# Mixer outputs 8 to 15 begun with chunks 0 to 3 and their half sums kept in SBUF, with the first 13 weight units unsplit

## The chip, the cores and the metric

One Trainium2 chip, all 8 NeuronCores, one program on each with its own 256 of the 2048 tokens. The metric is the device time in microseconds of the slowest core. The kernel before takes 320.55 us (median of 3 runs, 320.29 to 321.08).

## The reference

One decoder layer on x (2048 tokens, width 1024), all in float32. `ada_w` times silu(c) gives six vectors of 1024: shift, scale and gate for each of two sub-layers.

```python
h = rmsnorm(x, ln_mix_g) * (1.0 + sc1) + sh1
b_gate, c_gate, xh = split(h @ w_in, 3)                       # 1024 -> 3 x 1024
x = x + gt1 * ((b_gate * causal_dwconv(c_gate * xh, w_conv)) @ w_out)   # 3 taps
h = rmsnorm(x, ln_ffn_g) * (1.0 + sc2) + sh2
u, g = split(h @ w_up, 2)                                     # 1024 -> 2 x 2816
x = x + gt2 * ((silu(causal_dwconv(u, w_conv)) * g) @ w_down)
```

## The kernel before

Activations lie transposed: 128 of the 1024 features on the partitions (a *chunk* k, 8 of them, `NK`), the core's 256 tokens and a halo of 2 to 4 as columns. A weight *unit* is a 128 x 1024 block of eight 128 x 128 tiles (512 KB). There are 98: units 0 to 23 (`U_IN`) for the mixer's 24 outputs, 24 to 31 (`U_OUT`) for its output product, from 32 on (`U_UP`) the up products, then the down products. The 48 `ada` blocks, also 512 KB each, are multiplied on VectorE with silu(c) and summed (`add_up`, L615): blocks 0 to 15 give scale and shift of chunks 0 to 7 for the first norm, 16 to 23 the first gate, 24 to 39 scale and shift of the second norm, 40 to 47 the second gate.

**Precision.** A product in float32 of the whole width is computed from split operands: ScalarE rounds a unit to `w_hi` (`split`, L433), VectorE takes the rest as `w_lo` (L677), likewise h_hi (L470) and h_lo (L651), and TensorE adds hi*hi, hi*lo and lo*hi (`product`, L881, L884, L885). Units in `RAW_UNITS` (before: 6, 7, 8, 17, 20, 22) are multiplied unsplit in float32, which runs as two passes (`raw_product`, L893).

**Units 0 to 7** are laid out by chunk: unit k holds the eight tiles of chunk k for mixer outputs 0 to 7, so TensorE can begin as soon as chunk 0 of h is there, and sums eight outputs in the eight PSUM banks at once. The units from 8 on hold all chunks of one output each. Output o goes to bank o % 8. Three outputs belong together, in the order c (3k), x (3k+1), b (3k+2): ScalarE copies c out (`copy_c`, L489, L490), VectorE multiplies m = x * c (`make_m`, L683), ScalarE scales it with one tap (`tap_m`, L498), VectorE adds the two other taps and multiplies with b (`make_y`: L691, L694, L698), then y_hi (ScalarE, L502) and y_lo (VectorE, L702). These free the banks for outputs o + 8.

**Queues.** Everything is written out by hand, per engine, in steps. SP issues all loads in one queue, in a fixed order: units 0 to 7 with two `ada` blocks ahead of each, then one unit after the other with at most one `ada` block between (`ada_step` sets after which); a ring of 7 raw units and of 8 `ada` blocks makes it wait for their users. ScalarE and VectorE run through *steps* s: in step s they do what output s - 1 allows (`mixer_step`), splits of about unit s + 4 (`splits_at`), and one `ada` block (`ada_step(j) == s`). All engines are in order, so whatever stands behind a wait waits too. In step 8 (`TILES`) ScalarE and VectorE handle the first three c, m and y.

**After the mixer** come the output products (x1 = x + gate * ..., L709), the sum of squares of the second norm (L907), and the first six up outputs, which use x1 * scale without the norm (v_hi L507, v_lo L715) and two columns for the shift (`make_v_shift_hi` L475 from L456 and L458, `make_v_shift_lo` L721). Their last unit thus needs shift 7, from `ada` block 39. Then h of the second norm (L660, L481, L670), and the other up and down products.

Of the kernel before, what the change touches and what calls it, by code (L numbers as in the profile page):

```python
# [19 lines left out]
ALU = mybir.AluOpType  # L20
# [24 lines left out]
DMA_SCRATCH = 8192  # L45
# [34 lines left out]
RAW_UNITS = (NK - 2, NK - 1, NK, 17, 20, 22)  # L80
# [32 lines left out]

def mixer_step(o):
    return max(TILES - 1, o) + 1
# [42 lines left out]
LEAD = 3  # L158

def ada_step(j):
# [19 lines left out]
def build_program():  # L181
# [12 lines left out]
    with ExitStack() as ctx:  # L194
# [6 lines left out]
        RAW, SPLIT, ADA = 7, 6, 8  # L201
        Y_RING, Z_RING, H_RING, SQ_RING = 4, 5, 3, 3
# [30 lines left out]
        gate = sb("gate", [P, 2, NK])  # L233
        ps = ctx.enter_context(nc.psum_tensor("ps", [P, BANKS, 512], F32))
# [58 lines left out]
        x_loaded = [sem(f"x_loaded{i}") for i in range(2)]  # L293
# [18 lines left out]
        chunk_done = sem("chunk_done")  # L312

# [47 lines left out]
        def _(sp):  # L361
            sp.dma_start(c_row, c_in).then_inc(c_loaded, 16)
            for i in range(2):
                ks = slice(i * NK // 2, (i + 1) * NK // 2)
                sp.dma_start(x[:, ks, :], x_in[:, ks, :]).then_inc(x_loaded[i], 16)
# [14 lines left out]
            for k in range(NK):  # L380
                load_ada(2 * k)
                load_ada(2 * k + 1)
                if k == 0:
                    sp.dma_start(cols[:], cols_in).then_inc(const_loaded, 16)
                load_weights(k)
            j = 2 * NK
            for n in range(NK, UNITS):
                load_weights(n)
                while j < len(ADA_BLOCKS) and ada_step(j) <= max(n, NK + LEAD) - LEAD:
                    load_ada(j)  # L390
                    j += 1
# [6 lines left out]
        def _(pool):  # L398
# [12 lines left out]

            for stage in range(2):
# [3 lines left out]
        def _(act):  # L416
            def square_pair(i):
                act.wait_ge(x_loaded[i // 2], 16)
# [16 lines left out]
            def copy_rstd(stage):  # L435
# [5 lines left out]
                act.activation(rstd[:, 0:n], ps[:, RSTD, 0:n], ACT.Copy).then_inc(rstd_copied, 1)  # L441

# [94 lines left out]
            for i in range(NK // 2):  # L537
# [3 lines left out]
            split(0)  # L541
            act.wait_ge(bias_made, 1)
            for k in range(NK):
                make_scale(0, k)
                if k > 0 and k not in RAW_UNITS:
                    split(k)
                make_shift(0, k)
                if k == 0:
                    copy_rstd(0)
                make_first_h(k)  # L550
                make_first_h_hi(k)
            for s in range(TILES, LAST_STEP):
                if s == TILES:
                    copy_c(0)
                    tap_m(0)
                    copy_c(1)
                    tap_m(1)
                    split(NK + 1)
                    copy_c(2)
                    tap_m(2)  # L560
                    for n in splits_at(s)[1:]:
                        split(n)
                for k in range(NK):
                    if mixer_step(3 * k) == s > TILES:
                        copy_c(k)
                for f in range(NF):
# [23 lines left out]
                if s > TILES:  # L590
# [7 lines left out]
                for k in range(NK):  # L598
                    if mixer_step(3 * k + 1) == s > TILES:
# [9 lines left out]
        def _(dve):  # L609
# [75 lines left out]
            def make_y(k):  # L685
# [12 lines left out]
                dve.tensor_tensor(y(k), ps[:, (3 * k + 2) % BANKS, 0:N2], y(k), ALU.mult).then_inc(y_made, 1)  # L698
# [75 lines left out]
            take_mean(0)  # L774
# [5 lines left out]
            dve.tensor_scalar(halo_bias[:], cols[:, v:v + NK], cols[:, V_MASK:V_MASK + 1], None, ALU.mult).then_inc(bias_made, 1)  # L780
            dve.wait_ge(cond_made, 1)
            for k in range(NK):
                add_up(2 * k)
                add_up(2 * k + 1)
                if k == 0:
                    split(0)
                    make_xr(0)
                if k + 1 < NK:
# [332 lines left out]
```

## Time and profile before

| | |
|---|---|
| device time, median of 3 runs | 320.55 us (320.29 to 321.08) |
| device time of the profiled execution | 322.13 us |
| its span, slowest core (core 4) | 320.6 us |
| spans of the 8 cores | 318.8 to 320.6 us |
| busy: TensorE, VectorE, ScalarE, GpSimd | 302.1, 242.5, 166.9, 3.9 us |
| instructions | 7024 |
| moved | 79.20 MB, mean 247 GB/s |

The device time holds some 1.5 us around the span. In the views PE is TensorE's matmul, PEld its weight load, DVE VectorE, ACT ScalarE, POOL GpSimd, SP the engine that issues the transfers; "busy" of PE counts pipelined matmuls. Cores 3 and 4 had a mean granted TensorE clock of 0.995, the others 1.000.

### The profile page before, as it was taken

The page shows a single profiled execution, that of the slowest core. Times are in us where ns is not written, and L with a number is a line of the kernel's source. Part 1 is how long each engine was busy: PE and PEld are TensorE (multiplying, and loading weights), DVE is VectorE, ACT ScalarE, POOL GpSimd, SP SyncE. Part 2 cuts the span into 40 slices and gives each one's busy share as a digit, 9 for nine tenths or more (in the row PEclk, how much of TensorE's full clock was granted, in tenths as well). Part 3 has the DMA queues.
Part 4 walks back from the last instruction along what each step waited for, and adds up shares of the span by engine and source line. Part 5 has one row for each costly group of instructions (what it writes and reads, how often), then busy time and mean ns, then how long its engine had stood idle before and what let it go on. Part 6 is the DMA issues. An engine that isn't in the chain of part 4 may idle for free.

```text
span 320.6 us, 7024 instructions; the slowest of 8 cores (318.8 to 320.6 us)
## 1 busy us (share of the span) xinstructions
PE 302.1 (94%) x2440; PEld 293.2 (91%) x2440; DVE 242.5 (76%) x410; ACT 166.9 (52%) x296; POOL 3.9 (1%) x10
## 2 busy tenths in 40 slices
PE   6887679999999999989999999999999999999996
PEld 3787668899999899989899999999999999999996
DVE  0689984889996999899779999977877774445510
ACT  2545545464435577767577766736465563333300
POOL 1200000000000000000000000000000000000000
PEclk9979999999999999999999999999999999999999
DMA  6999999999999999997638888976686677754000
GB/s 166 298 316 337 337 329 309 318 317 334 321 331 327 319 327 331 323 303 209 208 131 242 236 255 263 303 237 241 199 285 190 206 203 221 221 190 131 31 24 17
DMA packets 22645, 79.20 MB, mean 247 GB/s; under 512 B 2513, under 2 KB 3665, under 8 KB 22610
## 3 DMA queue, kind: packets, MB, share of 16 engines
q1 hardware_dynamic: 22610, 78.75, 77.3%
q8 instruction: 20, 0.33, 0.4%
q14 instruction: 15, 0.12, 0.2%
HBM read 77.69 MB, written 1.05 MB: 246 GB/s over the span
## 4 chain that ended last, share of the span: by engine, by line
PE 68%; DVE 10%; issue 8%; DMA 5%; ACT 5%; SPq 2%; DVEq 0%; ACTq 0%
PE ps L881 21%; PE ps L885 21%; PE ps L884 21%; PE ps L893 6%; DMA raw<-weights 5%; DVE ada L615 4%; DVE w_lo L677 3%; ACT w_hi L433 1%; SPq L378 1%; DVE h_lo L670 1%; DVE x L709 1%; ACT shift L458 1%; DVE h L660 1%; ACT sq L465 1%; ACT h_hi L470 1%
## 5 line engine op out<-in xcount | busy, mean ns | idle before, releaser
L881 PE MATMUL ps<-h_hi,w_hi 128*128 128x258 f32 (+2 forms) x448 | 126.8, 283 | 8.6 <-DVE h_lo L651 7.2
L885 PE MATMUL ps<-h_hi,w_lo 128*128 128x258 f32 (+2 forms) x448 | 125.5, 280 | 0.0
L884 PE MATMUL ps<-h_lo,w_hi 128*128 128x258 f32 (+2 forms) x448 | 125.1, 279 | 0.0
L433 ACT ACTIVATE w_hi<-raw 128x1024 fp32r<-128x1024 f32 x92 | 96.5, 1053 | 35.5 <-PE ps L881 25.3
L677 DVE TENSOR_TENSOR w_lo<-raw,w_hi 128x1024 fp32r<-128x1024 f32 x92 | 111.1, 1219 | 3.0 <-ACT w_hi L433 2.7
L881 PEld LDWEIGHTS ps<-h_hi,w_hi 128*128 128x128 f32 x448 | 84.4, 188 | 10.6 <-issue 10.5
L884 PEld LDWEIGHTS ps<-h_lo,w_hi 128*128 128x128 f32 x448 | 84.4, 188 | 0.1
L885 PEld LDWEIGHTS ps<-h_hi,w_lo 128*128 128x128 f32 x448 | 84.3, 188 | 0.0
L881 PE MATMUL ps<-mid_hi,w_hi 128*128 128x256 f32 (+2 forms) x288 | 80.9, 281 | 1.8 <-DVE mid_lo L721 1.0
L884 PE MATMUL ps<-mid_lo,w_hi 128*128 128x256 f32 (+2 forms) x288 | 80.0, 278 | 0.0
L885 PE MATMUL ps<-mid_hi,w_lo 128*128 128x256 f32 (+2 forms) x288 | 80.0, 278 | 0.0
L615 DVE SCALAR_TENSOR_TENSOR ada<-ada,cond 128x1024 f32<-128x1024 f32 x48 | 57.9, 1218 | 1.0 <-DMA ada<-ada_t 1.0
L881 PEld LDWEIGHTS ps<-mid_hi,w_hi 128*128 128x128 f32 x288 | 54.1, 188 | 2.2 <-issue 2.2
L884 PEld LDWEIGHTS ps<-mid_lo,w_hi 128*128 128x128 f32 x288 | 54.1, 188 | 0.0
L885 PEld LDWEIGHTS ps<-mid_hi,w_lo 128*128 128x128 f32 x288 | 54.1, 188 | 0.0
L768 DVE SCALAR_TENSOR_TENSOR work<-ps,gate,x 128x256 f32<-128x256 f32 x8 | 3.9, 484 | 33.9 <-PE ps L885 33.9
L527 ACT ACTIVATE work<-ps,cols_sb 128x256 f32<-128x256 f32 x19 | 8.9, 467 | 23.4 <-PE ps L885 23.4
L742 DVE SCALAR_TENSOR_TENSOR work<-ps,cols_sb,work 128x256 f32<-128x256 f32 x19 | 9.1, 481 | 9.1 <-ACT work L527 8.9
L448 ACT ACTIVATE scale<-mod_sum,scale_bias,cols_sb 128x1 f32<-128x1 f32 x16 | 6.2, 384 | 17.6 <-DVE ada L615 17.6
L531 ACT ACTIVATE work<-work 128x256 f32<-128x256 f32 x22 | 9.2, 419 | 9.7 <-DVE work L745 9.4
L893 PE MATMUL ps<-more_h,raw 128*128 128x260 f32 (+1 forms) x48 | 11.6, 385 | 0.3 <-ACT more_h L465 0.3
L871 PEld LDWEIGHTS ps<-ones 128*128 128x128 f32 x62 | 10.2, 258 | 1.5 <-issue 1.5
(82 smaller groups left out, 208.4 us busy)
## 6 DMA issues: line engine op xcount, KB each, us to landing
raw<-weights SPq DMA_DIRECT2D x98, 512.0 KB, 6.4
ada<-ada_t SPq DMA_DIRECT2D x48, 512.0 KB, 15.2
x<-x_t SPq DMA_DIRECT2D x2, 520.0 KB, 5.5
out_t<-work SPq DMA_DIRECT2D x8, 128.0 KB, 3.3
cols_sb<-cols SPq DMA_DIRECT2D x1, 77.5 KB, 9.6
work<-c_row SPq DMA_DIRECT2D x1, 4.0 KB
```

What stands on the lines that cost most here:

```text
L433: act.activation(row_of(w_hi_rows, n), raw[:, n % RAW, :], ACT.Copy).then_inc(w_hi_made, 1)
L448: act.activation(scale[:, stage, k:k + 1], mod_sum[:, v:v + 1], ACT.Identity, scale=cols[:, gain:gain + 1], bias=scale_bias[:, stage, k:k ...
L527: act.activation(z(f), u[:, HALO:N2], ACT.Copy, scale=cols[:, tap:tap + 1]).then_inc(u_tapped, 1)
L531: act.activation(z(f), z(f), ACT.Silu).then_inc(silu_made, 1)
L615: dve.scalar_tensor_tensor(out=block_of, in0=block_of, scalar=1.0, in1=cond[:], op0=ALU.mult, op1=ALU.mult, accum_out=mod_sum[:, v * NK + ...
L677: dve.tensor_tensor(row_of(w_lo_rows, n), raw[:, n % RAW, :], row_of(w_hi_rows, n).bitcast(F32), ALU.subtract).then_inc(w_lo_made, 1)
L742: dve.scalar_tensor_tensor(out=z(f), in0=u[:, 1:1 + OWN], scalar=tap(1), in1=z(f), op0=ALU.mult, op1=ALU.add).then_inc(u_tap1, 1)
L871: pe.matmul(ps[:, SUMS - 1, 0:P], ones[:], ones[:], start=True, stop=True)
L881: first = pe.matmul(out_cols, hi, v_hi, start=start, stop=False)
L884: pe.matmul(out_cols, hi, v_lo, start=False, stop=False)
L885: op = pe.matmul(out_cols, lo, v_hi, start=False, stop=stop)
L893: return pe.matmul(ps[:, o % BANKS, 0:cut.stop - cut.start], raw[:, n % RAW, tile * P:(tile + 1) * P], h_in(k)[:, cut], start=k == 0, stop ...
```

## The change

With `EARLY` = 4 and `CHUNKED` = 12, the first 16 mixer outputs are laid out anew. Units 0 to 3 hold chunks 0 to 3 for outputs 8 to 15, units 4 to 11 chunks 0 to 7 for outputs 0 to 7, and each of units 12 to 15 chunks 4 to 7 of two of the outputs 8 to 15 (`PER_UNIT` = 2). TensorE sums units 0 to 3 in the eight banks, ScalarE copies the half sums to a new SBUF tile `partial` (`save_half`), TensorE computes outputs 0 to 7 in the same banks, and as each bank is freed ScalarE copies its half sum back (`restore_half`), and units 12 to 15 add to it. Units 0 to 12 are raw. All products of the mixer now take 260 columns, also the b outputs (258 before), and y reads them from column `HALO`.

Around it: x is loaded in four pieces and squared as they land, and `cols` comes ahead of the `ada` blocks; the silu of c stands between the second and third square; ScalarE does one Silu on a constant at the start, GpSimd one power; TensorE's warm-up is 11 + 5 + 3 products instead of 14 + 9 + 8. `ada` blocks 8 to 15 are loaded behind units 5, 7, 8 and 9. The scratch for DMA descriptors in SBUF falls from 8192 to 2048 bytes, and makes room for `partial`.

```diff
-RAW_UNITS = (NK - 2, NK - 1, NK, 17, 20, 22)
+EARLY = NK // 2
+CHUNKED = EARLY + NK
+PER_UNIT = TILES // (NK - EARLY)
+RAW_UNITS = (*range(CHUNKED + 1), 17, 20, 22)
...
+def mixer_unit(o):
+    return max(CHUNKED - 1, o if o >= 2 * TILES else CHUNKED + (o - TILES) // PER_UNIT)
 def mixer_step(o):
-    return max(TILES - 1, o) + 1
+    return mixer_unit(o) + 1
...
 def split_until(s):
-    if s < TILES:
-        return NK + 1
-    return min(UNITS, s + 4 + (s > TILES))
+    if s < CHUNKED:
+        return CHUNKED + 3
+    return min(UNITS, s + 4 + (s > CHUNKED))
...
     if j < 5 * NK:
-        return TILES + 2 + (j - 2 * NK) * (U_UP + 1 - TILES - 2) // (3 * NK - 1)
+        return CHUNKED + (j - 2 * NK) * (U_UP + 1 - CHUNKED) // (3 * NK - 1)
...
-            for k in range(NK):
+            for k in range(EARLY):
                 load_ada(2 * k)
                 load_ada(2 * k + 1)
...
                 load_weights(k)
+            for n in range(EARLY, CHUNKED):
+                load_weights(n)
+                if n in MORE_ADA_BEHIND:
+                    k = EARLY + MORE_ADA_BEHIND.index(n)
+                    load_ada(2 * k)
+                    load_ada(2 * k + 1)
...
+            def save_half(i):
+                act.wait_ge(half_done, i + 1)
+                act.activation(partial[:, i, :], ps[:, i, 0:N1], ACT.Copy).then_inc(half_saved, 1)
+
+            def restore_half(i):
+                act.wait_ge((c_copied, m_made, y_made)[i % 3], i // 3 + 1)
+                act.activation(ps[:, i, 0:N1], partial[:, i, :], ACT.Copy).then_inc(half_restored, 1)
...
+                if k == EARLY - 1:
+                    for i in range(TILES):
+                        save_half(i)
+            for n in range(CHUNKED + 1, split_until(0)):
+                split(n)
+            for s in range(CHUNKED, LAST_STEP):
+                if s == CHUNKED:
                     copy_c(0)
+                    restore_half(0)
                     tap_m(0)
+                    restore_half(1)
                     copy_c(1)
                     tap_m(1)
-                    split(NK + 1)
+                    restore_half(2)
+                    restore_half(3)
                     copy_c(2)
+                    restore_half(4)
                     tap_m(2)
-                    for n in splits_at(s)[1:]:
+                    for n in splits_at(s):
                         split(n)
+                    for i in range(5, TILES):
+                        restore_half(i)
...
+            for k in range(EARLY):
+                take_raw(k)
+                pe.wait_ge(h_made, k + 1)
+                for tile in range(TILES):
...
+                    op = raw_product(k, TILES + tile, k, tile, k == 0, k == EARLY - 1)
...
+                for o in range(TILES):
+                    if k == 0:
+                        pe.wait_ge(half_saved, o + 1)
+                    op = raw_product(n, o, k, o, k == 0, k == NK - 1)
...
+            for n in range(CHUNKED, 2 * TILES):
...
+                for i in range(PER_UNIT):
+                    o = TILES + (n - CHUNKED) * PER_UNIT + i
+                    pe.wait_ge(half_restored, o - TILES + 1)
+                    for k in range(EARLY, NK):
...
+                            in_product(n, o, k, tile, restored=True)
```

**VectorE behind the chunks.** Before, from the last `ada` blocks of the first norm on (each m is `work<-ps,work`, each y three rows of which the last is `work<-ps,work` 128x258 again):

```order
L615 SCALAR_TENSOR_TENSOR ada,mod_sum<-ada,cond 128x1024 x2
L651 TENSOR_TENSOR h_lo<-more_h,h_hi 128x260
L683 TENSOR_TENSOR work<-ps,work 128x260
L651 TENSOR_TENSOR h_lo<-more_h,h_hi 128x260
L691 SCALAR_TENSOR_TENSOR work<-work,cols_sb 128x258
L694 SCALAR_TENSOR_TENSOR work<-work,cols_sb 128x258
L698 TENSOR_TENSOR work<-ps,work 128x258
L683 TENSOR_TENSOR work<-ps,work 128x260
L677 TENSOR_TENSOR w_lo<-raw,w_hi 128x1024
```

And now, the same place with what each waits for:

```order
L718 TENSOR_TENSOR w_lo<-raw,w_hi 128x1024 [waits w_hi_made] x2
L724 TENSOR_TENSOR work<-ps,work 128x260 [waits chunk_done,c_copied]
L692 TENSOR_TENSOR h_lo<-more_h,h_hi 128x260 [waits h_made,h_hi_made]
L732 SCALAR_TENSOR_TENSOR work<-work,cols_sb 128x258 [waits m_tapped]
L735 SCALAR_TENSOR_TENSOR work<-work,cols_sb 128x258 [waits conv_tap1]
L739 TENSOR_TENSOR work<-ps,work 128x258 [waits conv_tap0,chunk_done]
L724 TENSOR_TENSOR work<-ps,work 128x260 [waits chunk_done,c_copied]
L732 SCALAR_TENSOR_TENSOR work<-work,cols_sb 128x258 [waits m_tapped]
```

The splits of units 13 and 14 now stand ahead of m0, y0 and m1, and the splits of units 0 to 5 and 9 to 12 are gone.

**VectorE up to the split of unit 16**, now, from m2 on:

```order
L724 TENSOR_TENSOR work<-ps,work 128x260 [waits chunk_done,c_copied]
L718 TENSOR_TENSOR w_lo<-raw,w_hi 128x1024 [waits w_hi_made]
L656 SCALAR_TENSOR_TENSOR ada,mod_sum<-ada,cond 128x1024 [waits ada_loaded0]
L656 SCALAR_TENSOR_TENSOR ada,mod_sum<-ada,cond 128x1024 [waits ada_loaded1]
L743 TENSOR_TENSOR mid_lo<-work,mid_hi 128x258 [waits y_hi_made] x2
L732 SCALAR_TENSOR_TENSOR work<-work,cols_sb 128x258 [waits m_tapped]
L735 SCALAR_TENSOR_TENSOR work<-work,cols_sb 128x258 [waits conv_tap1]
L739 TENSOR_TENSOR work<-ps,work 128x258 [waits conv_tap0,chunk_done]
L743 TENSOR_TENSOR mid_lo<-work,mid_hi 128x258 [waits y_hi_made]
L656 SCALAR_TENSOR_TENSOR ada,mod_sum<-ada,cond 128x1024 [waits ada_loaded2]
L724 TENSOR_TENSOR work<-ps,work 128x260 [waits chunk_done,c_copied]
```

Between w_lo 15 and w_lo 16 there are now three `ada` blocks, m3, y2, y3 and three y_lo (`mid_lo`); the rows of y3 and of w_lo 16 follow behind the last one here. Before, one y_lo and one `ada` block stood between them.

**ScalarE behind the chunks**, now (`work<-ps` copies c, `ps<-partial` restores, 128x258 `work<-work,cols_sb` is the tap):

```order
L451 ACTIVATE w_hi<-raw 128x1024 [waits raw_loaded6,w_used]
L451 ACTIVATE w_hi<-raw 128x1024 [waits raw_loaded0,w_used]
L515 ACTIVATE work<-ps,cols_sb 128x4 [waits chunk_done]
L516 ACTIVATE work<-ps 128x256
L467 ACTIVATE ps<-partial 128x260 [waits c_copied]
L524 ACTIVATE work<-work,cols_sb 128x258 [waits m_made]
L467 ACTIVATE ps<-partial 128x260 [waits m_made]
```

The first restore, for which TensorE's unit 12 waits, stands behind the splits of units 13 and 14.

## Rows read from the trace of the kernel before

**Rows 1.** The page: busy time of TensorE, and the transfers in 40 slices.

```profile
PE 302.1 (94%) x2440; PEld 293.2 (91%) x2440; DVE 242.5 (76%) x410; ACT 166.9 (52%) x296; POOL 3.9 (1%) x10
...
DMA  6999999999999999997638888976686677754000
```

**Rows 2.** Windows (us): length, busy per engine, granted clock, transfers' share, GB/s.

```profile
19.40:54.00 34.60, 27.10 (x182) 24.71 (x182) 28.95 (x51) 17.95 (x38) 0.00 (x0) 0.98 0.99 330
57.40:103.00 45.60, 45.27 (x337) 43.57 (x338) 39.51 (x66) 20.86 (x38) 0.00 (x0) 1.00 1.00 326
103.00:152.00 49.00, 46.27 (x400) 45.51 (x400) 46.86 (x87) 34.53 (x74) 0.85 (x1) 1.00 0.95 303
152.00:320.60 168.60, 165.14 (x1433) 164.58 (x1432) 117.64 (x191) 84.22 (x131) 0.00 (x0) 1.00 0.61 192
17.10:20.40 3.30, 3.30 (x17) 3.30 (x17) 2.14 (x6) 1.30 (x3) 0.00 (x0) 0.50 0.96 314
20.50:54.00 33.50, 26.00 (x177) 23.61 (x177) 27.86 (x49) 17.95 (x38) 0.00 (x0) 1.00 0.99 330
```

**Rows 3.** Chain that ended last, 130 to 156 us: start, us, engine, what.

```profile
137.52 1.23 DVE ada L615 x2
...
141.12 0.39 ACT halo_shift L456
...
142.09 0.06 DVE mid_lo L721
```

**Rows 4.** Waits, to 110 us and from 50 to 160 us: total, times, longest.

```profile
PE ps L881 <- DVE h_lo L651: 7.2, 5, 1.7
...
PE ps L881 <- DVE mid_lo L721: 1.0, 1, 1.0
```

**Rows 5.** Timeline of VectorE: start, us, line, operands, idle before and releaser.

```profile
73.02 0.43 DVE L698 TENSOR_TENSOR work<-ps,work 128x258 f32<-128x258 f32 x1 [0.54 <-PE ps L885]
...
98.89 0.49 DVE L691 SCALAR_TENSOR_TENSOR work<-work,cols_sb 128x258 f32<-128x258 f32 x1 [2.66 <-ACT work L498]
```

**Rows 6.** Chain from 8 us, and ScalarE's timeline at 75.6: landings of weights.

```profile
8.01 17.43 DMA raw<-weights
...
75.64 1.07 ACT L433 ACTIVATE w_hi<-raw 128x1024 fp32r<-128x1024 f32 x1 [0.31 <-DMA raw<-weights]
```

**Rows 7.** TensorE: timeline at 19 and 21 us, chain at 81 us.

```profile
19.43 0.57 PE L881 MATMUL ps<-h_hi,w_hi 128*128 128x260 f32 x1
...
21.07 0.28 PE L881 MATMUL ps<-h_hi,w_hi 128*128 128x260 f32 x1
...
21.42 0.28 PE L881 MATMUL ps<-h_hi,w_hi 128*128 128x260 f32 x1
...
81.27 3.48 PE ps L893 x16
```

**Rows 8.** Timeline of VectorE and ScalarE: the prices of m, y and hand-offs.

```profile
51.10 0.43 DVE L683 TENSOR_TENSOR work<-ps,work 128x260 f32<-128x260 f32 x1 [2.30 <-ACT work L490]
...
51.45 0.42 DVE L651 TENSOR_TENSOR h_lo<-more_h,h_hi 128x260 fp32r<-128x260 f32 x1
...
51.63 0.51 ACT L498 ACTIVATE work<-work,cols_sb 128x258 f32<-128x258 f32 x1 [0.63 <-DVE work L683]
...
52.25 0.49 DVE L691 SCALAR_TENSOR_TENSOR work<-work,cols_sb 128x258 f32<-128x258 f32 x1 [0.38 <-ACT work L498]
...
54.79 1.04 ACT L433 ACTIVATE w_hi<-raw 128x1024 fp32r<-128x1024 f32 x1
...
64.40 0.43 DVE L702 TENSOR_TENSOR mid_lo<-work,mid_hi 128x258 fp32r<-128x258 f32 x1 [0.62 <-ACT mid_hi L502]
...
65.35 2.36 DVE L677 TENSOR_TENSOR w_lo<-raw,w_hi 128x1024 fp32r<-128x1024 f32 x2 [0.52 <-ACT w_hi L433]
...
88.03 0.49 DVE L691 SCALAR_TENSOR_TENSOR work<-work,cols_sb 128x258 f32<-128x258 f32 x1
...
89.63 1.22 DVE L677 TENSOR_TENSOR w_lo<-raw,w_hi 128x1024 fp32r<-128x1024 f32 x1
```

More of the change, by code:

```diff
@@ L362, in _ @@
             sp.dma_start(c_row, c_in).then_inc(c_loaded, 16)
-            for i in range(2):
-                ks = slice(i * NK // 2, (i + 1) * NK // 2)
-                sp.dma_start(x[:, ks, :], x_in[:, ks, :]).then_inc(x_loaded[i], 16)
+            for i in range(X_LOADS):
+                sp.dma_start(x[:, 2 * i:2 * i + 2, :], x_in[:, 2 * i:2 * i + 2, :]).then_inc(x_loaded[i], 16)
+            sp.dma_start(cols[:], cols_in).then_inc(const_loaded, 16)
             def load_weights(n):
@@ L535, in make_mid_hi @@
                 act.activation(mid_hi[:, f, :], z(f), ACT.Copy).then_inc(mid_hi_made, 1)
-            for i in range(NK // 2):
+            act.wait_ge(consts_made, 2)
+            act.activation(sq[:, 0, 0:1], ones[:, 0:1], ACT.Silu)
+            for i in range(NK // 4):
                 square_pair(i)
@@ L540, in _ @@
             act.activation(cond[:].rearrange("p (b n) -> p b n", b=2), ps[:, 0:2, :], ACT.Silu).then_inc(cond_made, 1)
-            split(0)
+            for i in range(NK // 4, NK // 2):
+                square_pair(i)
             act.wait_ge(bias_made, 1)
@@ L783, in _ @@
                 add_up(2 * k)
+                if k > 0:
+                    make_xr(k)
                 add_up(2 * k + 1)
                 if k == 0:
-                    split(0)
                     make_xr(0)
-                if k + 1 < NK:
-                    make_xr(k + 1)
-                if k > 0 and k not in RAW_UNITS:
-                    split(k)
-                if k not in RAW_UNITS:
-                    make_first_h_lo(k)
-            make_first_h_lo(NK - 2)
-            for s in range(TILES, LAST_STEP + 1):
+                else:
+                    make_first_h_lo(k - 1)
+            for n in range(CHUNKED + 1, split_until(0)):
+                split(n)
+            for s in range(CHUNKED, LAST_STEP + 1):
                 for k in range(2):
@@ L922, in spread_rstd, with in_product @@
                 op.then_inc(rstd_spread, 1)
-            def in_product(n, o, k, tile):
-                cut = slice(HALO, N1) if o % 3 == 2 else slice(0, N1)
-                product(n, tile, ps[:, o % BANKS, 0:cut.stop - cut.start], h_hi[:, k, cut], h_lo[:, k, cut], k == 0, k == NK - 1,
-                        tile == 0)
+            def in_product(n, o, k, tile, restored=False):
+                product(n, tile, ps[:, o % BANKS, 0:N1], h_hi[:, k, :], h_lo[:, k, :], k == 0, k == NK - 1, tile == 0, restored)
             def v_product(n, o, k, tile):
@@ L971, in _ @@
-            for o in range(TILES, IN_OUTS):
+            warm_up(3)
+            for k in range(EARLY):
+                take_raw(k)
+                pe.wait_ge(h_made, k + 1)
+                for tile in range(TILES):
+                    if k == 0 and tile == RSTD:
+                        pe.wait_ge(rstd_copied, 1)
+                    op = raw_product(k, TILES + tile, k, tile, k == 0, k == EARLY - 1)
+                    if k == EARLY - 1:
+                        op.then_inc(half_done, 1)
+                    elif tile == TILES - 1:
+                        op.then_inc(w_used, 1)
@@ L972, in _ @@
+            for o in range(2 * TILES, IN_OUTS):
                 prev = o - BANKS
                 if o in RAW_UNITS:
[L974 to L980 removed]
```

143 lines of the change are left out of this document (74 added, 69 removed).

## The prediction

> **What bounds the kernel now.** I read the page first: TensorE is busy for 94% of the span, so the quick answer is TensorE, and the transfers are at nine tenths or more from 8 to 152 us [rows 1]. An average over stages hides who sets the pace, so the windows come next [rows 2]. To 54 us TensorE is busy for 27.1 of 34.6 us and the transfers for 99% at 330 GB/s: chunks and weights arrive too slowly. From 57.4 to 103 us TensorE is full. From 103 to 152 us VectorE is busy for 46.9 of 49 us while TensorE has 2.7 us free, and after 152 us only TensorE is full. The chain in order of time says what the third stretch waits for: the last of the shift and scale sums (`ada` block 39, L615) ends at 141.0, goes through ScalarE's shift and its high part, and VectorE's low part at 142.09 releases TensorE [rows 3]. TensorE waited 1.0 us for exactly that [rows 4]. So whatever TensorE gains or loses before is levelled there: **the end of the kernel is 141.0 us of VectorE plus a tail that doesn't change.** VectorE in turn has run nearly without a pause since 98.89 [rows 5].
>
> **The front on TensorE.** Before, the first product starts at 19.43 [rows 7] and eight units fill the time to about 53.5. A split product takes 0.354 us (21.07 to 21.42), a split unit of eight 2.83 us; a raw unit 3.48 us [rows 7]. Ten more units are raw (13 + 3 against 6), so TensorE gets 10 x 0.65 = 6.5 us of work more, in exchange for being fed earlier: unit 0 no longer waits for a split, and chunks 0 to 3 serve two units each. A third of the early products has 260 columns instead of 258, under 0.2 us together. With the small edits ahead of it (x in four loads, `cols` first, the power and table warmed up) I let unit 0 start between 15 and 18.4 us. Units 0 to 11 are 12 x 3.48 = 41.8 us; with 2 to 5 us of waits for the first chunks, unit 11 ends between 59 and 64 us, I take 61.7. None of these edits is worth anything in the sum, because of what unit 12 waits for.
>
> **When unit 12 can start.** ScalarE and VectorE are in order, and ahead of `copy_c(0)`, `restore_half(0)` and `make_m(0)` stand the splits of units 13 and 14. When do these weights land? The third weight block, ninth of the big blocks, landed at 25.4 and the weights of unit 18, fortieth, at 75.6 [rows 6]: 31 blocks in 50.2 us, 1.62 us each, in a queue that was full all the time. In the new order of loads units 13 and 14 are blocks 32 and 33: 25.4 + 23 x 1.62 = 62.6 and 64.2. (Their issues wait for units 6 and 7 of TensorE, at about 44 and 48 us; blocks queued ahead hide that. If they ran out, both would come later.) Then split 14 (1.04), copy_c 0.5 and the restore, about 0.4 like the other 260-column copies [rows 8]: unit 12 starts at 66.2, 4.5 us after TensorE was free. Units 12 to 15 are 3.48 + 3 x 2.83 = 12.0 and some waits for restores, to about 78.9.
>
> **VectorE, the term that decides.** Its splits of units 0 to 5 and 9 to 12 go, 11.4 us at 1.14. But they lay in front of 65 us, where the changed VectorE has only the 16 first `ada` blocks and small work, and idles. Its work that remains starts with split 13 at 62.6 + 1.1 = **63.7**. Before, split 13 started at 66.5 (the second of the pair of 65.35 [rows 8]) and the last `ada` ended at 141.0: 74.5 us. To carry over:
> - Extra: m, y and y_lo of chunks 0 to 2 and the last h_lo, which were done before 65 us, now come behind it, since the outputs end with unit 11 or 12. y is 1.60 (88.03 to 89.63), the others 0.34 (51.10 to 51.45) [rows 8]: 3 x 1.60 + 7 x 0.34 = **+7.2**.
> - Idle that doesn't come again: 2.66 for a late tap at 98.89 and 0.54 for TensorE [rows 5], **-3.2**.
> - New hand-offs, since each m is followed at once by what needs ScalarE's tap of it. m to y takes 51.10 to 52.25, which leaves 0.8 idle for y1 and for y3, 0.45 for y0 (an h_lo lies between); m2, tap, split 15, w_lo 15 takes 0.53 to the tap, 0.42 for it, 1.04 for the split and 0.1 to VectorE, less m's own 0.34, 1.75; y_lo 2 waits 0.6 [rows 8]. Together **+4.4**.
>
> 63.7 + 74.5 + 7.2 - 3.2 + 4.4 = 146.6 against 141.0: **+5.6 us**. The order of `ada` blocks changes (12 of them come up to two steps later), their number up to block 39 does not. On the way w_lo 16 is done near 85.3, while TensorE ended unit 15 at 78.9 and waits 6.4 us; before, unit 16 started at 78.4. ScalarE loses ten splits (10 us) and gets 16 copies (6.4 us); it has half its time free. The smaller DMA scratch moves no instruction: I take zero and have no row that could give it a sign.
>
> The bounds: no new hand-off idle at all gives +1.2; all of it and none of the old idle saved +8.8. A landing 0.1 us per block faster or slower moves either by 2.3.
>
> **Rule against row.** With 8 cores loading, the rows show 326 to 330 GB/s at a busy share of 0.99 or more [rows 2]. The Trainium skill, "DMA: Bandwidth & Descriptors", section Specifications, puts the HBM limit of a core at about 358 GB/s; by that, an estimate, the 23 blocks up to the weights of 13 would come some 3.5 us earlier, and the sum would be about +2.1. The trace never reaches it over a window, so I keep the row.
>
> **The numbers.** The profiled execution has a span of 320.6 us and a device time of 322.13; the median of the runs is 320.55. It is 1.6 us over the median, partly because its core ran at half clock from 17.1 to 20.4 [rows 2]. I add the difference to the median: 320.55 + 5.6 = 326.1. A measurement of this kernel can tell about 0.3% (1 us) from no change.
>
> **Rivals.**
> 1. *The hand-offs are filled* (0.15). Waits of VectorE overlap others I counted, +1.2 to +3: 322 to 323.5. For it: from 103 to 152 us VectorE is busy for 46.9 of 49 us [rows 2], with the same kind of hand-offs.
> 2. *TensorE falls to half clock in its new gap* (0.08). The 3.3 us at 0.50 [rows 2] cost it some 1.7 us. From w_lo 16 at 85.3 its units 16 to 23 take 5 x 2.83 + 3 x 3.48 = 24.6, so it reaches unit 24 at about 110 and, with the 21 open products of units 24 to 26 (7.4), stands within 1 us of VectorE's y_lo 7 (111.1 before, 116.7 now); another 1.7 us makes it last there, less what it idles later: about +1 on the forecast, 327 to 329.5. The Trainium skill, "TensorE: Matmul & The Clock Gate", Part 1, says that an idle array is put to half clock and must be kept busy to get the full one back. Against it: gaps of up to 1.7 us [rows 4] from 20.5 to 54 left the clock at 1.00 [rows 2]; none in these rows is as long as 6.4.
> 3. *Faster* (0.12): the weights of 13 and 14 land while TensorE is still in unit 9 or 10, so VectorE splits in its idle time. It needs a start of that split by 58.1 us for a draw, since the 5.6 us must be made up. Then TensorE goes from 61.7 through 12.0 us to unit 16 at 73.7 instead of 78.4. The transfers bound the gain: `ada` block 39 is the 77th, 25.4 + 68 x 1.62 = 135.6, and done 1.2 later, 136.8, at best 4.2 us ahead of 141.0. With a part of that lost on late splits I price it at 317. Against it: 23 blocks would have to land in 31.6 us, 1.37 each, which is 380 GB/s where the rows show 330.
> 4. *No change* (0.08): the same with a start near 58, or the front doesn't get earlier at all and neither do the hand-offs cost: 319.6 to 321.5.
>
> The forecast itself, 323.5 to 328.5, has 0.57. The range 321.0 to 329.0 leaves out the faster case and the ends of the others. Faster 0.12, same 0.08, slower 0.80.
>
> **What would show it.** Right: VectorE almost idle from 52 to 63 us; ScalarE waiting for transfers of `raw` at 62 to 64; TensorE idle 4 to 5 us ahead of its first restored product and again about 6 ahead of unit 16; the last `ada` of the first 40 at 145 to 148; the tail from there as before. Wrong: w_lo 16 done before 80 us, or the chain between 100 and 140 us on TensorE or transfers. If VectorE starts at 63.7 and yet ends block 39 at 142, then my hand-offs and extras are what failed; if the split of 13 starts before 58, the landing count is.

## The result

The changed kernel takes 329.79 us (median of 4 runs, 329.25 to 330.93) where the kernel before takes 320.56 (4 runs, 320.29 to 321.08): a ratio of 1.0291, interval 1.0270 to 1.0311. That is 9.2 us slower. The forecast was 326.1 and its range ended at 329.0: the sign was right and most of the path, but the size was too small, and TensorE, which the forecast left out of the sum, turned out to be as late as VectorE.

In several later groups of runs single cores ran at a lower clock; every time and span below is taken from undisturbed runs or cores only.

The page of the changed kernel, the lines that answer to [rows 1]:

```profile
PE 311.6 (95%) x2336; PEld 298.5 (91%) x2336; DVE 231.0 (70%) x400; ACT 163.6 (50%) x303; POOL 4.2 (1%) x11
...
PEclk9999999979699999999999999999999999999999
DMA  6999999989929999999636688777876556755000
GB/s 156 315 324 340 325 350 297 334 276 292 303 83 279 310 352 327 339 331 319 215 128 217 215 277 285 228 276 212 289 222 230 189 179 215 235 213 131 17 33 17
```

Two things are new: slices 9 and 11 of the TensorE clock, and slice 12 of the transfers (90 to 98 us), which moves 83 GB/s; the whole stretch from 57.4 to 103 us had 326 before [rows 2].

Windows of the changed kernel (length, busy per engine, granted clock, transfers' share, GB/s), to be held against [rows 2]:

```profile
57.40:103.00 45.60, 37.29 (x217) 34.19 (x216) 33.62 (x60) 20.63 (x45) 0.00 (x0) 0.89 0.83 260
103.00:152.00 49.00, 48.52 (x409) 47.79 (x408) 45.47 (x80) 31.68 (x68) 0.85 (x1) 1.00 0.99 326
67.10:70.50 3.40, 3.40 (x10) 2.63 (x9) 2.30 (x6) 1.89 (x8) 0.00 (x0) 0.50 0.98 312
84.10:91.00 6.90, 5.49 (x25) 5.52 (x26) 6.61 (x13) 3.67 (x8) 0.00 (x0) 0.51 0.87 315
```

From 57.4 to 103 TensorE now has 8.3 us free (it had 0.3) and part of what it does runs at half clock. From 103 to 152 it has 0.5 us free; before it had 2.7. **So in the third stretch TensorE is full too, which the forecast had not expected.**

What TensorE waited for from 57 to 155 us, and VectorE's timeline at the places that the forecast named:

```profile
PE ps L919 <- DVE w_lo L718: 5.9, 1, 5.9
PE ps L930 <- ACT ps L467: 2.4, 1, 2.4
PE ps L919 <- DVE mid_lo L762: 0.5, 1, 0.5
```

```profile
63.21 1.23 DVE L718 TENSOR_TENSOR w_lo<-raw,w_hi 128x1024 fp32r<-128x1024 f32 x1 [9.56 <-ACT w_hi L451]
...
69.74 0.49 DVE L732 SCALAR_TENSOR_TENSOR work<-work,cols_sb 128x258 f32<-128x258 f32 x1 [0.71 <-ACT work L524]
...
73.42 1.23 DVE L718 TENSOR_TENSOR w_lo<-raw,w_hi 128x1024 fp32r<-128x1024 f32 x1 [1.66 <-ACT w_hi L451]
...
84.04 1.22 DVE L718 TENSOR_TENSOR w_lo<-raw,w_hi 128x1024 fp32r<-128x1024 f32 x1
...
114.84 0.49 DVE L732 SCALAR_TENSOR_TENSOR work<-work,cols_sb 128x258 f32<-128x258 f32 x1 [1.12 <-ACT work L524]
...
146.60 1.22 DVE L656 SCALAR_TENSOR_TENSOR ada<-ada,cond 128x1024 f32<-128x1024 f32 x1
```

These rows are of core 0, the slowest. The split of 13 starts at 63.2 (forecast 63.7) after 9.6 us of idle; the hand-offs idle 0.71 and 1.66 where the forecast had 0.8 and 1.75; the low part of 16 ends at 85.3 (85.3); block 39 ends at 147.8 (146.6). ScalarE waited for the weights exactly there:

```profile
62.05 1.06 ACT L451 ACTIVATE w_hi<-raw 128x1024 fp32r<-128x1024 f32 x1 [7.14 <-DMA raw<-weights]
63.56 1.06 ACT L451 ACTIVATE w_hi<-raw 128x1024 fp32r<-128x1024 f32 x1 [0.45 <-DMA raw<-weights]
```

### The profile page after: what moved, and what is told of

The parts are those of the page before. It is cut to its first block, busy times and chain, and to the rows that moved or that the text cites. A ratio compares the mean times of both kernels' runs of the same rounds, so it can differ in the third digit from the quotient of the medians.

```text
span 327.7 us, 6818 instructions; the slowest of 8 cores (325.2 to 327.7 us)
## 1 busy us (share of the span) xinstructions
PE 311.6 (95%) x2336; PEld 298.5 (91%) x2336; DVE 231.0 (70%) x400; ACT 163.6 (50%) x303; POOL 4.2 (1%) x11
## 4 chain that ended last, share of the span: by engine, by line
PE 72%; DVE 9%; DMA 7%; issue 6%; ACT 3%; POOL 1%; SPq 0%; DVEq 0%; ACTq 0%; POOLq 0%
PE ps L919 20%; PE ps L923 20%; PE ps L922 19%; PE ps L930 12%; DMA raw<-weights 4%; DVE ada L656 2%; DMA x<-x_t 2%; DVE w_lo L718 2%; DVE h_lo L711 1%; DVE work L735 1%; POOL rstd_col L424 1%; PE ps L953 1%; DVE work L732 1%; DVE h L701 1%; DVE work L724 1%
## 5 line engine op out<-in xcount | busy, mean ns | idle before, releaser
L919 PE MATMUL ps<-h_hi,w_hi 128*128 128x256 f32 (+2 forms) x368 | 104.7, 285 | 6.4 <-DVE w_lo L718 5.9
L923 PE MATMUL ps<-h_hi,w_lo 128*128 128x256 f32 (+2 forms) x368 | 104.0, 283 | 0.0
L922 PE MATMUL ps<-h_lo,w_hi 128*128 128x256 f32 (+2 forms) x368 | 103.7, 282 | 0.0
L919 PEld LDWEIGHTS ps<-h_hi,w_hi 128*128 128x128 f32 x368 | 70.2, 191 | 7.1 <-issue 7.0
L922 PEld LDWEIGHTS ps<-h_lo,w_hi 128*128 128x128 f32 x368 | 70.2, 191 | 0.1
L923 PEld LDWEIGHTS ps<-h_hi,w_lo 128*128 128x128 f32 x368 | 70.3, 191 | 0.0
L930 PE MATMUL ps<-h,raw 128*128 128x260 f32 x114 | 27.7, 402 | 0.0
L930 PEld LDWEIGHTS ps<-h,raw 128*128 128x128 f32 x114 | 22.8, 203 | 3.9 <-issue 0.3
L930 PE MATMUL ps<-sq,raw 128*128 128x260 f32 x90 | 21.8, 395 | 2.4 <-ACT ps L467 2.4
L930 PEld LDWEIGHTS ps<-sq,raw 128*128 128x128 f32 x90 | 17.6, 196 | 5.6 <-issue 2.8
```

Source lines behind the costliest of these rows:

```text
L919: first = pe.matmul(out_cols, hi, v_hi, start=start, stop=False, skip_group_check=restored)
L922: pe.matmul(out_cols, hi, v_lo, start=False, stop=False, skip_group_check=restored)
L923: op = pe.matmul(out_cols, lo, v_hi, start=False, stop=stop, skip_group_check=restored)
L930: return pe.matmul(ps[:, o % BANKS, 0:N1], raw[:, n % RAW, tile * P:(tile + 1) * P], h_in(k), start=start, stop=stop, skip_group_check=res ...
```

## The theories and the experiments

After the result three theories stood. **V**: VectorE's chain alone sets the end, as forecast. **T**: TensorE does, from the start of unit 16 on, with its half clock. **L**: the late issues of loads do. A fourth reading joins the first two: both engines start again together at the low part of 16 (85.3) and run **abreast** to block 39. On core 0 TensorE arrives 0.5 us ahead there. On the other cores of this execution it is between 0.7 ahead and behind: cores 1, 3 and 7 show no such wait, so on them TensorE comes last, and in the third group's profile of the same kernel seven of eight cores show none.

| kernel | undisturbed runs | time, us | median span of undisturbed cores, us | ratio to before (interval) |
|---|---|---|---|---|
| change | 4 | 329.79 | 326.3 | 1.0291 (1.0270 to 1.0311) |
| change again, second group | 0 | - | 326.1 (4 cores) | - |
| change again, third group | 2 | 329.25 | 326.2 | 1.028 (1.0189 to 1.0371) |
| gap filled | 5 | 328.48 | 326.3 | - |
| gap filled, again | 6 | 329.27 | 326.1 | 1.0245 (1.0222 to 1.0269) |
| 16 raw | 1 | 328.62 | 325.6 | - |
| less VectorE | 3 | 330.31 | 326.7 | - |
| 16 raw, less VectorE | 5 | 324.76 | 321.95 | - |
| two sums early | 0 | - | 324.65 (6 cores) | - |
| two sums early, again | 3 | 327.91 | 324.65 | 1.0205 (1.0161 to 1.0249) |
| splits behind | 0 | - | 323.5 (2 cores) | - |
| splits behind, again | 4 | 326.92 | 323.95 | 1.0209 (1.0172 to 1.0246) |
| before, front edits | 4 | 321.57 | 318.65 | 1.0043 (1.0027 to 1.0058) |
| 13 to 16 raw | 9 | 320.97 | 318.5 | 1.0017 (1.0002 to 1.0032) |
| the same, two sums early | 12 | 321.04 | 318.8 | 1.0016 (0.9993 to 1.0038) |
| the same, y high early | 8 | 321.60 | 319.0 | 1.0010 (0.9996 to 1.0024) |
| the same, hand-offs filled | 9 | 321.63 | 319.0 | 1.0007 (0.9989 to 1.0026) |
| the same, taps early | 9 | 320.15 | 317.85 | 0.9986 (0.9968 to 1.0003) |
| before, taps early | 2 | 320.60 | 317.7 | - |

The kernel before has a median span of 318.4, 318.0, 317.9, 318.4 and 318.4 in the five groups, in the order of the runs. A time is that of the slowest core, and the cores of the changed kernel lie further apart (325.2 to 327.7 in the profiled run), so both columns are needed.

### Which engine: four runs

Gap filled:

```diff
+                if o == 2 * TILES:
+                    pe.wait_ge(y_made, prev // 3 + 1)
+                    for _ in range(24):
+                        pe.matmul(ps[:, 0, 384:512], ones[:], ones[:], start=True, stop=True)
```

16 raw:

```diff
-RAW_UNITS = (*range(CHUNKED + 1), 17, 20, 22)
+RAW_UNITS = (*range(CHUNKED + 1), 16, 17, 20, 22)
```

> The change with unit 16 raw as well: TensorE no longer waits for the low part of 16 at 85.3 but can start at about 79.6 as soon as y of chunk 2 is made, for 0.65 us more of products, and no long gap for the clock; VectorE and ScalarE have one split less (1.14 us each). Theory V: -1.1 to -1.7 us. Theory T: start 5.7 us earlier, 2.7 us of half clock saved, 0.65 us lost: -7 us, until VectorE takes over. Theory L (the late issues of loads between 76 and 104 us set the end): 0 to -1.

Less VectorE:

```diff
-                block_of = ada[:, j % ADA, :]
+                cut = slice(0, P) if 24 <= j < 30 else slice(0, D)
+                block_of = ada[:, j % ADA, cut]
```

> The change with the ada blocks 24 to 29 multiplied and summed over 128 of their 1024 columns (so six of the scale sums of the second stage leave out seven eighths); all six lie between 102 and 124 us in the changed kernel. VectorE has 6 x 1.02 = 6.1 us less to do there, after unit 16 has started. Theory V alone: -6 us. Theory T: 0, since TensorE is busy without a gap from 85.5 to 148. Both chains abreast, both from the low part of 16 at 85.3: -0.5 us, the one wait of TensorE for VectorE that is left at 148. Theory L: 0.

> Both edits: unit 16 raw and six ada blocks summed over 128 columns. Theory V alone: -7.2 us. Theory T: -7, the same as with unit 16 raw alone. Both chains abreast: neither edit alone gains more than 1.7 us, together -5 to -7.5 us, as far as the landings allow (block 39 landed at 143.8, 4 us ahead of its sum). Theory L: at most -1.

The kernels with less VectorE work leave out seven eighths of six scale sums; they serve only to take time off VectorE.

Measured against the change (by the median core): gap filled 0.0, 16 raw -0.7, less VectorE +0.4, the last two together **-4.4**. Taken by the time of the slowest core: -1.3, -1.2, +0.5, -5.0. V alone asked for -6 from the third, T alone for -7 from the second and for at least -2.5 from the gap filled; both are out. Each engine hides what the other gains, and only the two edits together pay: the chains run abreast. For the two edits together the lower end of "abreast" was -5, so this is 0.6 short by the median core and within it by the slowest. The third run shows why it gained nothing. VectorE is busy 41.0 us from 103 to 152 instead of 45.5, TensorE is as full as without the edit, and VectorE now also waits for TensorE's outputs and for a landing, which it did not in the changed kernel:

```profile
103.00:152.00 49.00, 48.34 (x406) 47.55 (x405) 40.99 (x77) 30.56 (x68) 0.85 (x1) 1.00 0.99 330
```

```profile
DVE work L725 <- PE ps L931: 1.7, 1, 1.7
...
DVE work L725 <- PE ps L924: 1.0, 1, 1.0
DVE ada L657 <- DMA ada<-ada_t: 1.0, 1, 1.0
```

The gap filled, again, in a group of its own with a ratio:

> The changed kernel with the gap ahead of unit 16 filled with matmuls of ones, again, for a ratio to before: 1.025 to 1.028 if both chains run abreast behind the low part of 16 (the changed kernel has 1.029 and 1.028), 1.020 if TensorE alone sets the end.

Its ratio is 1.0245 (1.0222 to 1.0269), just under what "abreast" gave (1.025 to 1.028) and away from T's 1.020. Its core 4, in windows and in what TensorE waits for:

```profile
79.70:91.00 11.30, 10.75 (x81) 10.18 (x81) 10.03 (x18) 5.12 (x12) 0.00 (x0) 1.00 0.69 203
...
103.00:152.00 49.00, 47.94 (x403) 47.11 (x403) 46.62 (x83) 32.58 (x72) 0.85 (x1) 1.00 0.94 303
```

```profile
PE ps L930 <- ACT ps L467: 2.5, 1, 2.5
PE ps L919 <- DVE mid_lo L762: 1.0, 1, 1.0
```

The clock stays at 1.00 from 79.7 to 91 with the gap filled and falls to 0.51 with the gap open: the gap is the cause of that dip. All eight cores of this profile have 1.00 from 75 to 95 us, and all eight now wait 0.9 to 1.0 us for VectorE's low part, where five had waited 0.2 to 0.7 with the gap open: most of what TensorE gained is spent on it. Compared directly, the half clock costs 0 to 0.2 us on the median core; held against the kernel before of the same group, the median core is 7.9 and 7.7 us longer with the gap filled and 8.1 and 8.3 with it open, so 0.2 to 0.6. By the time it costs 1.3 to 1.5. That is more than V's 0.5, so on the slow cores the half clock does reach the end.

### What VectorE's idle time is worth

Two sums early:

```diff
+            add_up(2 * NK)
+            add_up(2 * NK + 1)
             for n in range(CHUNKED + 1, split_until(0)):
                 split(n)
```

> The change with the sums of ada blocks 16 and 17 (landed at 59.0 and 60.4) put ahead of the split of unit 13, into VectorE's 9.6 us of idle. Everything behind, the low part of 16 included, moves up by what leaves the later part. Theory V or both chains abreast from the low part of 16: -2.3 us (2 x 1.14). Theory T (front of TensorE) or L (late loads): 0 to -0.5.

> The changed kernel with the sums of ada blocks 16 and 17 in VectorE's idle time ahead of the split of 13, again, since the first run had no core at full clock all the way; there the low part of 16 came 2.2 us earlier. If idle time ahead of 63.2 is what the backlog pays for: -2 to -2.3 us against the changed kernel, ratio to before 1.021 to 1.023. If the wait for the high part of y takes it back as in the run with units 13 to 16 raw: 0 to -1.

Splits behind, on VectorE (on ScalarE likewise: the split of 13 behind `copy_c(1)`, that of 14 behind `restore_half(3)`):

```diff
-            for n in range(CHUNKED + 1, split_until(0)):
-                split(n)
...
                     make_y(0)
+                    split(CHUNKED + 1)
                     make_m(1)
                     make_y(1)
+                    split(CHUNKED + 2)
```

> The change with the splits of units 13 and 14 moved behind the first copies and restores on ScalarE, and behind y of chunk 0 and y of chunk 1 on VectorE: nothing of chunk 0 waits for the weights of 13 and 14 any more, so VectorE's m of chunk 0 starts at about 61.3 instead of 65.9, unit 12 at 63.3 instead of 66.3. Theory V / both abreast: VectorE's idle ahead of 63.2 shrinks by 1.9: -1.5 to -2.5 us. Theory L: the raw slots of 13 and 14 come free 1 to 2 us later, so 0 to +2 us.

> The order edit again (splits of units 13 and 14 behind the first copies on ScalarE, behind y of chunk 0 and of chunk 1 on VectorE), since only two cores kept full clock to 90 us in its first run; these had the low part of 16 at 81.7 instead of 84.8. Theory V / both abreast from that point: -2.5 to -3.2 us against the changed kernel. Theory L (raw slots of 13 and 14 come free later): 0 to +2.

Two sums moved into the idle time give -1.5 to -1.9 us, of 2 to 2.3 expected; the order alone gives -2.3 to -2.9, of 1.5 to 2.5 expected for the first run and 2.5 to 3.2 for the second. The sums and the second run of the order fall a little short. Both edits bring the low part of 16 forward, from a start at 83.5 (median core) to 81.5 and to 80.8, and with it both engines. L alone is out: the second edit frees the raw slots of 13 and 14 later and is faster all the same. The reference of the second and third group:

> The changed kernel itself, unaltered, as the reference on this chip for the others of this group: 329.8 us again, cores at full clock 326.3 us in the median of their spans.

> The changed kernel itself, unaltered, as the reference on this chip: 329.8 us, cores at full clock 326.3 us in the median of their spans.

It came out at 326.1 and 326.2 us by the median core.

### The front edits by themselves

```diff
-            for i in range(2):
-                ks = slice(i * NK // 2, (i + 1) * NK // 2)
-                sp.dma_start(x[:, ks, :], x_in[:, ks, :]).then_inc(x_loaded[i], 16)
+            for i in range(NK // 2):
+                sp.dma_start(x[:, 2 * i:2 * i + 2, :], x_in[:, 2 * i:2 * i + 2, :]).then_inc(x_loaded[i], 16)
+            sp.dma_start(cols[:], cols_in).then_inc(const_loaded, 16)
...
-            warm_up(14)
+            warm_up(11)
```

> The kernel before with the small front edits alone: x in four loads, cols right behind x, power and table warmed up, mean taken behind the bias, warm-ups of 11, 5 and 3. The forecast gave these no worth: 0 +- 0.5 us against before, unit 0 about 1 to 2 us earlier than 19.43 but block 39 at the same time. If the front does carry through to the end: -1 to -1.5 us.

Both expectations missed: +0.65 us by the median core, ratio 1.0043. Unit 0 did not start earlier: over the eight cores its first product starts between 19.25 and 20.74, median 19.9, where the kernel before has 19.10 to 20.70, median 19.95. But it started at half clock on all eight cores (0.55 us for the first product, where 0.36 is full clock), before only on cores 3 and 4. The window and TensorE's first product on core 0:

```profile
14.50:24.00 9.50, 6.59 (x29) 6.35 (x30) 6.21 (x12) 4.88 (x10) 0.15 (x1) 0.50 0.96 326
```

```profile
20.74 0.55 PE L886 MATMUL ps<-h_hi,w_hi 128*128 128x260 f32 x1 [2.62 <-DVE h_lo L656]
```

TensorE is free for 2.6 us ahead of unit 0 here, 1.4 to 2.9 on the eight cores, where the kernel before has at most 1.4. Since this kernel still splits unit 0, it waits for a low part that did not come earlier. How much of the 0.65 us is the clock and how much the order was not tried, nor was the shorter warm-up tried by itself.

### A repair, and what bounds it

Units 13 to 16 raw; no split stands ahead of the copies any more:

```diff
-RAW_UNITS = (*range(CHUNKED + 1), 17, 20, 22)
+RAW_UNITS = (*range(2 * TILES + 2), 20, 22)
```

> The change with units 13 to 16 raw as well (17 raw units and 20, 22), so that no split stands between the first ada blocks and unit 18. VectorE: m of chunk 0 at about 61.6 instead of 65.9 with the two splits gone, the splits of 15 and 16 gone (2.3) and the wait of 1.7 for the high part of 15; TensorE: 4 x 0.65 = 2.6 us more of products, but unit 12 at 63.3 instead of 66.3 and no long gap ahead of 16, so unit 16 ends near 81 instead of 91. Theory V / both abreast: -6 to -8 us against the changed kernel, that is 0 to +2 against before. Theory T with the cost of raw products: -4. Theory L: 0 to -2.

That is inside the -6 to -8 of the expectation: -7.7 to -7.8 us by the median core, back to 0.2% of before, though TensorE does 2.6 us more of products. Its windows:

```profile
57.40:103.00 45.60, 45.60 (x257) 41.14 (x257) 37.28 (x71) 21.09 (x50) 0.00 (x0) 1.00 1.00 328
103.00:152.00 49.00, 46.80 (x403) 45.87 (x401) 45.36 (x84) 33.43 (x74) 0.85 (x1) 1.00 0.91 303
```

TensorE has no gap, its clock stays at 1.00, and the transfers are back at a share of 1.00 and 328 GB/s: the starved queue was a consequence of the late splits, not a cause.

Three steps then take idle time from VectorE, each on top of the last: the two sums early; on ScalarE `make_y_hi(0)` and `make_y_hi(1)` ahead of the last restores; sums of `ada` blocks as filling between m and y.

> The same, and the sums of ada blocks 16 and 17 put into VectorE's idle time ahead of the first m. Theory V: 2 to 2.3 us below the kernel with units 13 to 16 raw alone, so -8 to -10 against the changed kernel and about 1 to 2 us below before (317 to 319.5 beside 320.5), unless TensorE, whose count of products is now the larger by 17 - 3 raw units, is last: then no difference between the two. The landing of ada block 39 (at the 1.62 us per block of the rows about 136) bounds both.

> Units 13 to 16 raw and ada blocks 16 and 17 early, and on ScalarE the high parts of y of chunks 0 and 1 are made before the restores 5 and 6 to 7, not behind them. In the run without this the 2.3 us of the two early sums were given back: VectorE waited 1.9 us for that high part (69.49) where the two sums had lain before, and ada block 39 ended at 139.2 as without them. If VectorE's chain still sets the end: -1.5 to -2 us against that run, 319 to 319.5. If TensorE (its 2.5 us of waits after 103 us are all there is) or the landing of block 39 (134.3) sets it: 0 to -0.5.

> The same, and three sums of ada blocks used as filling for hand-offs: block 17 between m and y of chunk 1, block 19 between m and y of chunk 3, and the low parts of y of chunks 2 and 3 behind a sum. It removes idle of 0.71 + 0.71 + 0.61 + 0.61 = 2.6 us from VectorE and no work. If VectorE's chain still sets the end: -1 to -2.6 us against the run with the high parts early, down to the landing of block 39 plus 1.2 (135.5 against 139.2 now); TensorE's waits of 2.5 us after 103 us bound both steps together, so about 318.5 is the lowest.

All three gave nothing (by the median core 318.5 and 318.8 in a group where the kernel before had 317.9, then 319.0 and 319.0 in one where it had 318.4). V failed here three times in a row. In the first of them VectorE lost the time at once:

```profile
69.49 0.77 DVE L741 TENSOR_TENSOR mid_lo<-work,mid_hi 128x258 fp32r<-128x258 f32 x2 [1.94 <-ACT mid_hi L528]
```

In the last it lost it at one place, here on core 0 and with 0.6 to 1.5 us on all eight cores. In VectorE's timeline and in ScalarE's:

```profile
105.15 0.49 DVE L730 SCALAR_TENSOR_TENSOR work<-work,cols_sb 128x258 f32<-128x258 f32 x1 [1.21 <-ACT work L524]
```

```profile
103.58 1.06 ACT L451 ACTIVATE w_hi<-raw 128x1024 fp32r<-128x1024 f32 x1 [1.72 <-DMA raw<-weights]
104.55 0.49 ACT L524 ACTIVATE work<-work,cols_sb 128x258 f32<-128x258 f32 x1
```

The tap of m of chunk 7 stands on ScalarE behind a split whose weights have not landed, and VectorE, in order, waits for the tap. The last two runs put the taps of chunks 5 to 7 (in the kernel before, 3 to 7) ahead of the split of their step:

```diff
-                    if mixer_step(3 * k + 1) == s > CHUNKED and s <= 2 * TILES:
+                    if mixer_step(3 * k + 1) == s > CHUNKED:
                         tap_m(k)
```

> The kernel with units 13 to 16 raw and filled hand-offs, and ScalarE's tap of m of chunks 5 to 7 ahead of the split of its step, not behind it. In the run without this, VectorE had gained 1.5 us by its low part of unit 18 (78.1 against 79.6) and had lost it again at 105.15: it waited 1.2 us for the tap of m of chunk 7, on ScalarE behind a split whose weights landed at 103.6. If that one tap is where landings level VectorE: ada block 39 1.0 to 1.2 us earlier (138.2) and -1 us on the whole, ratio to before 0.998. If TensorE (chunk 23 done at 102) or the landings level it elsewhere too: 0.

> The kernel before, with the same one edit: the taps of m of chunks 3 to 7 ahead of the split of their step on ScalarE. Before, VectorE waited 2.7 us at 98.89 for such a tap. The forecast took VectorE's chain from 66.5 to 141.0 as what sets the end of the kernel before; if so, this gives -1.5 to -2.7 us, ratio 0.992 to 0.995. If something later levels it, as in the repaired kernels: 0 to -0.5.

The first is confirmed by the cores: -1.15 us on the median core, and block 39 ends at 138.2 there instead of 139.2. By the ratios it is 1.0007 to 0.9986, 0.7 us, with intervals that overlap. It is the fastest version of the half sums, and its interval (0.9968 to 1.0003) still holds 1: not shown to beat the kernel before. The second failed in size: -0.7 us by the median core and -0.3 by the time (two runs), of 1.5 to 2.7 expected. The reason is in the trace that the forecast read. The 2.66 us of [rows 5] belong to core 4. The eight cores of the same execution wait 0 (cores 5 and 6) to 2.66 us for such taps, 1.1 on average. Core 1 has 0.6 in all:

```profile
DVE work L691 <- ACT work L498: 0.6, 1, 0.6
```

## Why the forecast missed, by its own steps

Two terms of the sum failed, both because they were read from one core. The base, block 39 of the kernel before at 141.0, is 139.7 on the median core, and the idle that doesn't come again, -3.2, is -1.1 on core 1. Beside them stands the premise that VectorE alone sets the end.

**What bounds the kernel now.** "Whatever TensorE gains or loses before is levelled there" fits the kernel before, where TensorE waits 0.8 to 1.2 us for VectorE at that point on all eight cores, and not the changed one. There TensorE has 0 to 0.7 us of waits for VectorE left between unit 16 and block 39, so the two chains are nearly equal and either of them would have set nearly the same end. The chain of VectorE alone still gave the right size, because both start from its low part of 16.

**The front on TensorE.** TensorE's timeline at its first restored product:

```profile
65.67 1.12 PE L930 MATMUL ps<-sq,raw 128*128 128x260 f32 x4 [2.42 <-ACT ps L467]
```

Unit 0 started at 19.2 on core 0 and between 16.5 and 19.2 on the eight (15 to 18.4 given). Unit 12 started at 65.7 (66.2 forecast) and unit 11 ended 2.4 us earlier, at 63.3 (61.7, 59 to 64 given). The front edits were priced at nothing; by themselves they cost the kernel before 0.65 us. In the changed kernel they are hidden, as the forecast said, by what unit 12 waits for.

**Landings of 13 and 14.** Right: ScalarE started their splits at 62.1 and 63.6, where 62.6 and 64.2 were counted. By the Trainium skill's limit for a core ("DMA: Bandwidth & Descriptors", Specifications: about 358 GB/s) they would have come 3.5 us sooner, an estimate; the rows stay at 326 to 330 over long windows, and the row was the better guide. But "blocks queued ahead hide that" failed later. The issuing queue is blocked by raw slots that come free only with the late splits:

```profile
SPq L383 <- DVE w_lo L718: 34.5, 13, 8.7
SPq L381 <- PE ps L919: 20.1, 4, 8.6
```

It issues nothing between 76 and 85 and nothing between 86 and 94 us, the stretch falls to 260 GB/s, and unit 27's weights are split only at 113.3. This is ScalarE there:

```profile
113.26 1.07 ACT L451 ACTIVATE w_hi<-raw 128x1024 fp32r<-128x1024 f32 x1 [1.46 <-DMA raw<-weights]
114.22 0.50 ACT L524 ACTIVATE work<-work,cols_sb 128x258 f32<-128x258 f32 x1
```

On core 0 the lateness reaches VectorE through the same tap as in the repaired kernel, 1.12 us of idle at 114.84, about the 1.2 us between 146.6 and 147.8. Like the 2.66 before, this belongs to single cores: cores 4 and 6 have 1.27 and 0.76 us there and the other five none. That the loads are late because of the late splits is shown by the repair, whose transfers stay at a share of 1.00; that nothing else lies in the 1.2 us is only argued.

**VectorE, the term that decides.** Start 63.2 and new hand-offs nearly as counted. The term "idle that doesn't come again, -3.2" was mis-sized: its 2.66 were core 4's (0.6 on core 1, 1.1 on average, and undoing the waits in the kernel before gave 0.7).

**The sum and its base.** This is the largest part of the miss. 141.04 and the 2.66 came from core 4, in an execution that was 1.6 us over the median, and the difference was then added to the median of 320.55. Block 39 starts at 138.40 on core 1 and at 138.02 on core 5, and ends 1.22 later, 139.6 and 139.2 (median of the eight 139.7):

```profile
138.40 1.22 DVE L615 SCALAR_TENSOR_TENSOR ada<-ada,cond 128x1024 f32<-128x1024 f32 x1
```

On the median core of the change block 39 ends at 146.6, as forecast, which is partly luck: the split of 13 starts 1.0 us sooner there (62.7) and the way from it to block 39 takes 1.0 longer. Held against 139.7 it is +6.9 and not +5.6. The rest lies in the execution: its median core (319.4) was 1.0 to 1.5 us above those of the later groups.

Account, by the execution profiled: forecast 326.1, plus 1.6 for the base, plus 1.2 for the late loads, plus 0.3 (block 39 to the end is 179.9 against 179.6), plus 0.5 since the profiled execution of the change (329.25) lies below its own median, is 329.7 against 329.79. The base by itself is 1.6, but with core 1's own rows both slips show together: there split 13 starts at 66.96 (65.82 and 1.14), block 39 ends at 139.6, 72.7 us later, and the idle that doesn't come again is 0.6 + 0.5. The sum becomes 63.7 + 72.7 + 7.2 - 1.1 + 4.4 = 146.9, +7.3 against 139.6, and 327.9 us. The median core's difference was 8.3 (326.2 against 317.9 in the third group). Core 1's start, in VectorE's timeline:

```profile
65.82 2.36 DVE L677 TENSOR_TENSOR w_lo<-raw,w_hi 128x1024 fp32r<-128x1024 f32 x2 [0.52 <-ACT w_hi L433]
```

**Rivals.** Rival 2, the half clock in the new gap, did happen: 3.4 us at 0.50 at 67 us and 6.9 us at 0.51 up to 91, where unit 16, from 85.5 to the next product at 91.05, took 5.5 us instead of 2.8. The chain:

```profile
85.51 0.56 PE ps L919
...
91.05 3.53 PE ps L930 x16
```

It was given 0.08 because gaps up to 1.7 us had left the clock alone. By the Trainium skill ("TensorE: Matmul & The Clock Gate", Part 1) an idle array is put to half clock and has to be kept busy; the trace agrees for the gaps of 2.4 and 5.9 us on core 0. It does not show that every gap of this length costs the clock: a gap of 2.5 us ahead of unit 12 on core 4 of the gap filled, again, left it at 1.00. The price given, about +1 and 327 to 329.5, fits what the filled gap returned (1.3 to 1.5 by the time); the measured 329.79 lies just above it. This rival should have been part of the forecast: its condition, a gap longer than any seen, followed from the forecast's own 6.4 us. Rival 1 (hand-offs filled) is out, they cost as counted; rivals 3 and 4 needed a split of 13 by 58 us, and it started at 63.2.

## What to carry to other kernels

When a change feeds one engine earlier, ask what the in-order engines do until their first new job: here VectorE and ScalarE stood 9.6 and 7.1 us at a split ahead of work that was ready. Price the moved work from the first instruction that waits for a landing, and look for work to put ahead of it; making the four units after it raw took out the splits, the gap and the starved loads at once. Take durations from one core if you must, but take the end, and every idle that you subtract or blame, from several cores, and add a difference only to the time of the execution that it was read from.

## What the runs showed of the hardware

With two engines abreast, removing 4.5 us of busy time from one changed nothing, and the same edit together with one on the other engine gave 4.4 to 5.0. The granted clock fell to 0.50 behind gaps of 2.4 and 5.9 us on one core, a gap of 2.5 us on another left it at 1.00, and 24 small matmuls of ones in the long gap kept it at 1.00 on all eight cores. With the front edits, shorter warm-ups among them, core 0 had 9.5 us at 0.50 and all eight cores began unit 0 at half clock, no earlier than before. Between the cores of one execution of the same program the wait for late taps was 0 us on two and 2.7 us on another.
